# Double norms with the scaled branch in PSUM and squares summed by pairs on VectorE

### What is the reference?

```python
x = x + rmsnorm(merged @ w_out[l], g_post_mix[l])
h = rmsnorm(x, g_pre_ffn[l])
f = (silu(h @ w_ffn_gate[l]) * (h @ w_ffn_up[l])) @ w_ffn_down[l]
x = x + rmsnorm(f, g_post_ffn[l])      # the next layer, or block, begins with rmsnorm(x, ...)
```

### What was edited?

VectorE writes the scaled branch into PSUM bank 4 instead of the SBUF tile XS, and adds it to X from there. Behind every second tile VectorE adds the two squares into ACC, and TensorE sums ACC with one matmul in place of one matmul for each square. ScalarE's squares wait for the pair sum instead of TensorE's square sum.

```diff
 # ScalarE, norm_tile
                     if k >= 2:
-                        act.wait_ge(sq_summed, pb // 8 * 7 + k - 1)
+                        act.wait_ge(sq_paired, pb // 2 + k // 2)
                     nc.scalar.activation(SQ[:, k % 2, :], src(k), ACT.Square).then_inc(sqp_ready, 1)
...
 # TensorE, square_sum
                 def one(k):
                     if k == 0:
                         pe.wait_ge(std_ready, n)
-                    pe.wait_ge(sqp_ready, pb + k + 1)
-                    MM(ps[:, 7, :], ones[:], SQ[:, k % 2, :], start=k == 0, stop=k == t - 1).then_inc(sq_summed if k < t - 1 else ssum_ready, 1)
+                    if k % 2:
+                        pe.wait_ge(sq_paired, pb // 2 + k // 2 + 1)
+                        MM(ps[:, 7, :], ones[:], ACC[:], start=k == 1, stop=k == t - 1).then_inc(sq_summed if k < t - 1 else ssum_ready, 1)
...
 # VectorE, post_norm
                 def part(k):
-                    link(VE.scalar_tensor_tensor(XS[:, k % 2, :], Dn[:, k, :], v(name, k), ps[:, 6, :], ALU.mult, ALU.mult))
+                    link(VE.scalar_tensor_tensor(ps[:, 4, :], Dn[:, k, :], v(name, k), ps[:, 6, :], ALU.mult, ALU.mult))
+                def pair(k):
+                    pb = NORMS[then][2]
+                    dve.wait_ge(sqp_ready, pb + k + 1)
+                    if k > 1:
+                        dve.wait_ge(sq_summed, pb // 8 * 3 + k // 2)
+                    VE.tensor_tensor(ACC[:], SQ[:, 0, :], SQ[:, 1, :], ALU.add).then_inc(sq_paired, 1)
+                    dve.wait_ge(sq_paired, pb // 2 + k // 2 + 1)
                 part(0)
                 for k in range(DT):
-                    VE.tensor_tensor(X[:, k, :], X[:, k, :], XS[:, k % 2, :], ALU.add).then_inc(x_done, 1)
+                    VE.tensor_tensor(X[:, k, :], X[:, k, :], ps[:, 4, :], ALU.add).then_inc(x_done, 1)
                     dve.wait_ge(x_done, XDONE[name] + k + 1)
                     if k + 1 < DT:
                         part(k + 1)
                     x_lo(split, then, k)
+                    if k % 2:
+                        pair(k)
```

More of the change, by code:

```diff
@@ L189, in build @@
         x_done = sem("x_done")
-        sqp_ready, sq_summed = sem("sqp_ready"), sem("sq_summed")
+        sqp_ready, sq_paired, sq_summed = sem("sqp_ready"), sem("sq_paired"), sem("sq_summed")
         g_lin = sem("g_lin")
```

### Where does the old version spend its time?

One profiled execution on the slowest core, in us unless ns is written; L12 is line 12 of the kernel. 1 busy time (PEld: TensorE's weight loads), 2 busy tenths in 40 slices (PEclk: granted clock), 3 DMA queues, 4 the chain that ended last, 5 costly groups with the idle time before them and its releaser, 6 DMA issues. The chain is left out here.

```text
span 2776.7 us, 34767 instructions
## 1 busy us (share of the span) xinstructions
PE 2742.1 (99%) x12594; PEld 2227.4 (80%) x12594; DVE 1226.2 (44%) x1605; ACT 1064.3 (38%) x1567; POOL 1276.3 (46%) x984
## 2 busy tenths in 40 slices
PE   9999999999999999999999999999999998999999
PEld 7777877888877788877888877888888876788887
DVE  6754556212247654555221268743224237443222
ACT  4344434222343444434222248533324338533222
POOL 5455443544454544443544445454444432354443
PEclk9999999999999999999999999999999999999999
DMA  4333322333333333332333323333333220233333
GB/s 143 97 101 97 94 91 76 97 93 98 99 100 91 93 98 99 99 91 76 95 95 99 99 86 97 91 99 93 96 98 129 76 84 16 61 98 93 97 98 98
DMA packets 72700, 259.18 MB, mean 93 GB/s; under 512 B 8192, under 2 KB 9088, under 8 KB 72448
## 3 DMA queue, kind: packets, MB, share of 16 engines
q1 hardware_dynamic: 71280, 254.17, 30.6%
q10 hardware_dynamic: 1296, 3.28, 0.3%
HBM read 255.31 MB, written 2.10 MB: 93 GB/s over the span
## 5 line engine op out<-in xcount | busy, mean ns | idle before, releaser
L357 POOL TENSOR_TENSOR w_lo<-w_raw,w_hi 128x512 fp32r<-128x512 f32 x476 | 629.7, 1323 | 1413.2 <-ACT w_hi L383 1412.2
L849 PE MATMUL ps<-H_hi,w_hi 128*128 128x512 f32 x2240 | 897.9, 401 | 11.1 <-DVE H_lo L1389 7.4
L851 PE MATMUL ps<-H_hi,w_lo 128*128 128x512 f32 x2240 | 872.7, 390 | 0.0
L850 PE MATMUL ps<-H_lo,w_hi 128*128 128x512 f32 x2240 | 872.4, 389 | 0.0
L383 ACT ACTIVATE w_hi<-w_raw 128x1024 fp32r<-128x1024 f32 x476 | 499.9, 1055 | 564.6 <-DMA w_raw<-w_all 564.3
L359 POOL TENSOR_TENSOR w_lo<-w_raw,w_hi 128x512 fp32r<-128x512 f32 x476 | 653.1, 1372 | 0.0
L849 PEld LDWEIGHTS ps<-H_hi,w_hi 128*128 128x128 f32 x2240 | 420.5, 188 | 118.9 <-issue 26.6
L850 PEld LDWEIGHTS ps<-H_lo,w_hi 128*128 128x128 f32 x2240 | 420.6, 188 | 96.6 <-issue 12.2
L851 PEld LDWEIGHTS ps<-H_hi,w_lo 128*128 128x128 f32 x2240 | 420.4, 188 | 88.2
L849 PE MATMUL ps<-Y_hi,w_hi 128*128 128x512 f32 x1168 | 457.2, 391 | 5.8 <-DVE Y_lo L1873 2.1
L851 PE MATMUL ps<-Y_hi,w_lo 128*128 128x512 f32 x1168 | 454.7, 389 | 0.0
(11 more groups left out here) (267 smaller groups left out, 2499.5 us busy)
## 6 DMA issues: line engine op xcount, KB each, us to landing
w_raw<-w_all SPq DMA_DIRECT2D x476, 512.0 KB, 3.5
X<-xT SPq DMA_DIRECT2D x8, 256.0 KB, 5.8
rel_bias<-bias ACTq DMA_DIRECT2D x1, 2048.0 KB, 9.0
outT<-X SPq DMA_DIRECT2D x8, 256.0 KB, 3.3
sguw<-sgu_wT ACTq DMA_DIRECT2D x2, 256.0 KB, 3.2
CS<-cossin SPq DMA_DIRECT2D x1, 256.0 KB, 7.4
sgub<-sgu_b ACTq DMA_DIRECT2D x2, 128.0 KB, 3.2
sgug<-sgu_g ACTq DMA_DIRECT2D x2, 128.0 KB, 3.3
```

The source lines that it names most:

```text
L357: nc.gpsimd.tensor_tensor(w_lo[:, s, 0:UNIT // 2], w_raw[:, s, 0:UNIT // 2], f(w_hi[:, s, 0:UNIT // 2]), ALU.subtract).then_inc(w_lo_half, 1)
L849: MM(out, wh, xh, start=start, stop=False)
L850: MM(out, wh, xl, start=False, stop=False)
L851: return MM(out, wl, xh, start=False, stop=stop)
```

### What were the times without the change?

| | before |
|---|---|
| time, median of 3 runs | 2778.31 us |
| profiled execution | 2778.45 us |
| its span | 2776.7 us |
| PE busy | 2742.1 us, 99% |
| DVE busy | 1226.2 us, 44% |
| ACT busy | 1064.3 us, 38% |
| POOL busy | 1276.3 us, 46% |
| granted TensorE clock, mean | 0.999 |
| step from one product of three matmuls to the next in the first double norm (448.02 to 448.71) | 0.69 us |
| PE's only waits from 444 to 482 us | 1.7 us before the first product of the norm, 0.43 us before that of the last tile |

### What was predicted before the run?

VectorE's chain was taken as the limit: 21.82 us less 2.0 plus 2.9, put at 22.8 against 22.5 before, about 0.25 us later per norm, 1 us over four, TensorE's 14 us becoming waiting. Forecast 2779 us, range 2773 to 2784.

### Did it help?

About level: a run takes 0.2% more time than it did.

The changed kernel takes 2784.04 us (median of 15 runs, 2781.14 to 2786.00) against 2778.28 us (median of 15 runs, 2777.26 to 2780.01) for the kernel before: a ratio of 1.002, 95% interval 1.0013 to 1.0027. It is slower by 5.8 us, and its runs spread more widely than those of before. The profiled execution took 2784.31 us, its span is 2782.6 us, and TensorE is busy 2740.1 us of it.

A forecast was written before the change was run, and what follows sets the result against it.

The forecast's parts named there:

- most likely no change: Whole kernel: predicted 2779 us; chances same 0.72, faster 0.16, slower 0.12.
- TensorE's saving of 14 us: Four of eight square sums per norm, about 0.86 us each, leave TensorE: 3.4 us per norm, 14 us in all.
- 2.0 us per norm back from adds that read PSUM: VectorE's eight adds per norm: 0.687 us each from PSUM instead of a mean of 0.932, giving back 2.0 us.
- 2.9 us spent on pair sums: VectorE, each norm: four new pair sums of about 0.69 us plus a gap cost 2.9 us.
- 22.8 us to the last pair: VectorE's chain in each norm up to the last pair sum becomes 22.8 us; to the last low half it was 21.82.
- Adds that read PSUM are no longer held up by GpSimd: VectorE's adds: reading PSUM, they take 0.687 us, as GpSimd's weight splits no longer hold them up.
- Each norm ends 0.25 us later: End of each norm: TensorE, in order, waits for the last pair sum; about 0.25 us per norm, 1 us over four.
- without a break: VectorE, first norm before: scale, add and low half of eight tiles run gapless from 443.08 to 464.90, 21.82 us.
- at 22.5: Kernel before: the last square sum could start 0.70 us, one product, behind the last low half, at 22.5 us.
- the same six products of 0.70 us: TensorE at each norm's end: behind the last pair stand the same square sum and six products of 0.70 us.
- The strongest way to a slower end: Pair sums and low halves read only SBUF; GpSimd holding up two more per norm by 0.9 us each gives about 2786 us.

### Why was the prediction nearly right in time and missed the cause of the loss?

The forecast was 2779 us, 2773 to 2784, most likely no change. Measured were 2784.04 us against 2778.28 before, at the very top of the range: a loss of 0.2%, small but clear of the noise (1.0013 to 1.0027). That the time still met the range is in part luck, for the term that cost most of the loss stood nowhere in the sum. A square sum, below, is the TensorE matmul that adds up a tile's squares; a pair sum is the VectorE add that joins the squares of two tiles, so that one such matmul does for both.

- *TensorE's saving of 14 us does not come through, because VectorE sets the pace.* Right. With four of the eight square sums per norm gone, TensorE waited 3.9 us per norm for VectorE's low halves of the activations, where it had waited 1.7. When the 14 us of matmul work were put back as idle matmuls, whose output is not used, nothing was lost by them.
- *VectorE: 2.0 us per norm back from adds that read PSUM, 2.9 us spent on pair sums, 22.8 us to the last pair.* Right in the terms; the sum 21.82 less 2.0 plus 2.9 gives 22.7, and the chain measured 23.04 us. The adds fell from 932 to 686 ns, the pair sums took 692 ns each. Of the remaining 0.3 us, nearly all is one low half that ran beside GpSimd's split of a weight unit: it took 1.47 us, and its counterpart in the kernel before 1.19. The chain is not without a break, as the prediction has it: before and after, 0.86 us of it are a wait for ScalarE's high half of the last tile.
- *Adds that read PSUM are no longer held up by GpSimd.* Right, and worth more alone than the whole change: with only the scaled branch moved to PSUM the kernel took 2774.55 us, 4.1 us less than before. The Trainium skill (SBUF — State Buffer, "Who interferes with whom") says that a VectorE instruction with two SBUF inputs contends with a GpSimd instruction that reads SBUF, and that one with at most one SBUF input doesn't, outside the modes that use both port pairs. This case's rows agree: beside the same weight split, the norm's first add took 1.62 us with both inputs in SBUF and 0.69 us with one in PSUM, and the slow low half reads two SBUF tiles.
- *Each norm ends 0.25 us later, because TensorE stands in order behind the last pair sum.* Right in kind, too small in size, where the clock held: with idle matmuls added on TensorE the last square sum of a norm started 0.37 to 0.55 us later than before, 1.8 us over the four norms where 1 us was counted. That it came as near as this is in part luck: the last square sum of before started 22.81 us behind the first scaled tile by the prediction's own rows (465.89 less 443.08), not at 22.5, and against 22.81 a chain of 22.8 would have forecast no shift.
- *Behind the last pair stand the same square sum and the same six products of 0.70 us.* This step failed. It took TensorE's waiting as free. In the first and the fourth norm of the profiled execution the step from matmul to matmul went from 0.23 to 0.43 us, in the one during the last of the waits of 1.21 and 1.36 us and in the other within 1 us behind it. The granted clock of the 8 us stretch fell to 0.57 and 0.79, and these two norms lost 3.27 and 2.22 us where 0.25 was counted. A product of three matmuls then costs 1.29 us.
- *The strongest way to a slower end: GpSimd holds up two more operations per norm, 2786 us.* The time came near, but not by this way: in the first norm one low half was held up, and it took 0.3 us more than the held-up one of before. That the two times lie near is chance.

The main cause of the measured loss: half of the squares' work moved from TensorE, which was busy almost without a gap from the norm's first product on, to VectorE, whose chain was nearly as long. TensorE then idled, and its clock fell to half for the end of some of the norms. Filling the idle time with useless matmuls, with VectorE's work unchanged, brought the kernel from 2784.04 to 2779.88 us (2778.28 and 2778.62 us for the kernel before beside each) and the clock back to 1.00 in all four norms: about 4.4 of the 5.9 us in the profiled execution (2.83 in the first norm, 1.59 in the fourth) are the clock, the other 1.5 us go with VectorE's longer chain. With the pair sums alone the kernel took 2789.79 us, 11.2 more than before, and with the move to PSUM alone 4.1 us less; the change as a whole lies between. The kernel of before itself issues idle matmuls ahead of each norm's first product (its function `keep_awake`; what they save was not measured), a hint that waiting might not be free; the new waits inside the norm had none.

What stays open is why the clock fell in two norms and not in the two others, whose waits are the same 3.9 us to a tenth. The wider spread of the changed kernel's runs (2781.1 to 2786.0 us, against 2777.3 to 2780.0) goes with the clock: nine of its 15 executions had a mean granted clock of 0.997 and a median of 2784.46 us, six had 0.998 and 2782.37 us. In a second set of 21 executions of the kernel before, 19 had 0.999 and a median of 2778.55 us, and the other two, with 0.998, took 2781.14 and 2781.34 us. That fits a number of fallen norms that differs from run to run, but which norms fell is known of one execution only.

### What carries over to other kernels?

Where two engines run level, taking work off one and giving part of it to the other makes the other the limit: add up both chains after the change before counting the saving. Idle time on TensorE was not free here, though its work was short of the limit; read the granted clock of the stretch after every change that makes it wait, and try an idle matmul in the gap as a quick test of what the clock costs. Where a kernel already holds idle matmuls in a gap, ask of every change whether it opens another gap without them. A change of two halves should be measured by halves: here one half gained 4.1 us and the other lost 11.2 us.

### What did the runs show of the hardware that was not expected?

In the changed kernel no single wait of TensorE in the norm was longer than 1.36 us, and still the clock fell to its lower level, from a matmul step of 0.23 us to one of 0.43 us (512 columns in 0.43 us are 1.2 GHz). How busy TensorE was just before doesn't tell the norms apart. In 8 us, taken at the same distance from each norm's small reciprocal, it was busy 5.13 to 5.22 us in all four; the clock fell at the end of the first of these stretches and about 1 us behind the last, and held behind the other two:

```profile
457.25:465.25 8.00, 5.13 (x17) 2.88 (x17) 6.79 (x10) 3.73 (x6) 0.00 (x0) 0.97 0.00 0
836.50:844.50 8.00, 5.22 (x17) 2.88 (x17) 6.72 (x10) 3.72 (x6) 0.00 (x0) 1.00 0.00 1
1277.25:1285.25 8.00, 5.15 (x17) 2.88 (x17) 6.79 (x10) 3.73 (x6) 0.00 (x0) 1.00 0.00 0
1654.00:1662.00 8.00, 5.15 (x17) 2.88 (x17) 6.80 (x10) 3.73 (x6) 0.00 (x0) 1.00 0.00 0
```

With the pair sums alone, too, one of four like norms kept its clock, at 5.3 us of waits. The Trainium skill (TensorE: Matmul & The Clock Gate, "What's actually happening") says that on a core that is warm or cold the clock has just these two levels, 2.4 and 1.2 GHz, and, of the matmuls at the lower one at a kernel's start, that their number differs from run to run of the same kernel. The steps of 0.23 and 0.43 us agree with the first; for the second, no run here looks at a kernel's start, but the traces show a difference between like norms of one execution, and the mean granted clock (0.997 or 0.998) one between executions of the changed kernel.
